# Weight slabs at an offset of 32 bytes instead of 64

### Which function is being tuned?

```python
def peer_ffn(x, w_query, sub_keys, u_tab, v_tab):
    ...
        u = u_tab[idx]
        h = jax.nn.gelu(jnp.einsum('bthkd,btd->bthk', u, xi).astype(jnp.float32), approximate=False)
        w = (gate * h).astype(xi.dtype)
        return jnp.einsum('bthk,bthkd->btd', w, v_tab[idx])
```

### Which lines change?

The offset of the skewed slabs in their slots goes from 16 values (64 bytes) to 8 values (32 bytes). Slots stay at 1088 values. Every place that writes or reads a skewed slab uses the same name, so nothing else changes; slabs at offset 0 stay there.

```diff
 RAW, RING = 4, 3
-SKEW, SLOT = 16, 1088
+SKEW, SLOT = 8, 1088
 AHEAD = RAW + 1
```

### What does the profiler show before the change?

How to read it: one execution, slowest core, us unless ns; L and a number is a source line. 1 busy time by engine, 2 the same in 40 slices (tenths; PEclk the granted TensorE clock), 3 DMA queues, 4 the chain that set the end, 5 groups by cost and what they waited for, 6 DMA issues and landing times. The chain is left out here.

```text
span 2073.3 us, 37782 instructions
## 1 busy us (share of the span) xinstructions
PE 2032.4 (98%) x13979; PEld 1885.0 (91%) x13979; DVE 1600.3 (77%) x2980; ACT 1254.9 (61%) x2707; POOL 1100.5 (53%) x604
## 2 busy tenths in 40 slices
PE   9899999999999999999999999999999999999999
PEld 8789998888999999877998888899999988997888
DVE  7667986677699889666698677768998978467676
ACT  6555577777566665655446777766666655555443
POOL 2207987777677774011697777767777525000000
PEclk9999999999999999999999999999999999999999
DMA  5145665555799999554565555678999966335554
GB/s 173 52 154 169 203 192 183 184 183 183 261 350 366 355 329 332 157 163 127 164 202 178 184 183 184 185 247 314 374 350 353 352 205 191 110 122 173 187 190 153
DMA packets 151095, 451.78 MB, mean 218 GB/s; under 512 B 20720, under 2 KB 25584, under 8 KB 150912
## 3 DMA queue, kind: packets, MB, share of 16 engines
q1 hardware_dynamic: 127936, 381.64, 55.8%
q0 software_dynamic: 22688, 67.72, 8.7%
q10 hardware_dynamic: 288, 0.01, 0.0%
HBM read 439.14 MB, written 9.44 MB: 216 GB/s over the span
## 5 line engine op out<-in xcount | busy, mean ns | idle before, releaser
L250 ACT ACTIVATE hi<-raw 128x1024 fp32r<-128x1024 f32 (+2 forms) x705 | 740.0, 1051 | 486.3 <-DMA raw<-in_peer_v 107.5
L259 POOL TENSOR_TENSOR lo<-raw,hi 128x1024 fp32r<-128x1024 f32 x256 | 619.2, 2430 | 196.5 <-ACT hi L250 194.6
L259 DVE TENSOR_TENSOR lo<-raw,hi 128x1024 fp32r<-128x1024 f32 (+2 forms) x449 | 543.6, 1214 | 187.2 <-ACT hi L250 186.4
L1535 PE MATMUL bank<-pe_middle,hi 128*128 128x384 f32 x2048 | 411.3, 341 | 2.3 <-DVE pe_middle L1864 1.1
L1535 PEld LDWEIGHTS bank<-pe_middle,hi 128*128 128x128 f32 x2048 | 348.5, 189 | 4.2 <-DVE pe_middle L1864 2.1
L1489 PE MATMUL bank<-xx,hi 128*128 128x512 f32 x1176 | 302.6, 396 | 0.0
L1500 PEld LDWEIGHTS bank<-xx,lo 128*128 128x128 f32 x2048 | 269.6, 188 | 13.5
L1500 PE MATMUL bank<-xx,lo 128*128 128x256 f32 x2048 | 280.7, 280 | 0.0
L1540 PE MATMUL bank<-pe_middle,lo 128*128 128x192 f32 x2048 | 266.9, 271 | 0.0
L1540 PEld LDWEIGHTS bank<-pe_middle,lo 128*128 128x128 f32 x2048 | 265.5, 191 | 0.0
L1489 PEld LDWEIGHTS bank<-xx,hi 128*128 128x128 f32 x1176 | 218.1, 189 | 41.2
(11 more groups left out here) (431 smaller groups left out, 3422.0 us busy)
## 6 DMA issues: line engine op xcount, KB each, us to landing
raw<-in_peer_u SPq DMA_DIRECT2D x256, 512.0 KB, 3.6
raw<-in_peer_v SPq DMA_DIRECT2D x256, 512.0 KB, 6.1
raw<-in_w_gate_up SPq DMA_DIRECT2D x44, 512.0 KB, 3.9
raw<-in_w_in SPq DMA_DIRECT2D x34, 512.0 KB, 4.4
raw<-in_gla_w_in SPq DMA_DIRECT2D x24, 512.0 KB, 3.8
raw<-in_w_down SPq DMA_DIRECT2D x22, 512.0 KB, 3.5
raw<-in_w_query SPq DMA_DIRECT2D x16, 512.0 KB, 3.5
pe_aside<-pe_stage SPq DMA_DIRECT2D x32, 256.0 KB, 4.4
```

What stands on the lines that cost most here:

```text
L250: act.activation(k.hi[:, n % RING, at_hi:at_hi + x * e], k.raw[:, n % RAW, 0:x * e], ACT.Copy).then_inc(k.hi_done, 1)
L259: eng.tensor_tensor(k.lo[:, n % RING, at_lo:at_lo + x * e], k.raw[:, n % RAW, 0:x * e], k.hi[:, n % RING, at_hi:at_hi + x * e].bitcast(F32 ...
L1535: pe.matmul(k.bank[V_BANK[c]][:, 0:2 * TD], cols, middle[:, v % MID].rearrange("p s t -> p (s t)"), start=(v == 0), stop=False, skip_group ...
```

### How fast was the old version?

| | before |
|---|---|
| time, median of 3 | 2071.7 us (2070.38 to 2074.11) |
| the profiled execution: time, span | 2075.05 us, 2073.3 us |
| PE busy | 2032.4 us (98%) |
| PEld (weight loads) busy | 1885.0 us (91%) |
| DVE, ACT, POOL busy | 1600.3, 1254.9, 1100.5 us |
| granted TensorE clock, mean | 0.996 of full speed |
| moved by DMA | 451.78 MB, mean 218 GB/s |

### What did the forecast say?

TensorE, 98% busy, was taken to bound the kernel, with only the pitch of loads and products free to move. A term of 0 ns on each of 3456 products left 2073 us, range 2062 to 2108.

### What happened to the run time?

Run time stayed within half a per cent, up by 0.46%.

The changed kernel takes 2084.21 us against 2072.78 us (medians of 5 runs of each): a ratio of 1.0046, 95% interval 1.0034 to 1.0058, so 7 to 12 us slower. The profiled execution took 2086.25 us with a span of 2084.5 us, PE busy for 2048.3 us (98%), at a mean granted clock of 0.993.

A forecast was written before the change was run, and what follows sets the result against it.

The forecast's parts named there:

- the likeliest case: Whole kernel: no change, 2073 us; within 0.2% had chance 0.43, slower by over 0.2% had 0.40, faster 0.17.
- What bounds the kernel there: Skewed slabs' products: TensorE, 98% busy, sets the time, so only the pitch between weight loads and products can move.
- 32 bytes should do what 64 do, and the term is 0 ns: Skewed 256-column products and low halves of 192-column ones: the smaller offset costs 0 ns on each of 3456 products.
- a group in the second block: Group without offset, one 256-column and two 128-column products in 0.34 us: 113 ns per load, speaking against a large offset price.
- The 114 ns: Pitch before the change in what it called the dense expert loop: eight 256-column products in 0.91 us, 114 ns each.
- The way to a slower time: Products at 32 bytes share part of a line with x during a load; some 10 ns each, 35 us, gives 2107 us.
- The 3456: Count of products the offset term was applied to: 2048 + 2 x 704.
- A TensorE that never waits: Assumption in the slower case: TensorE has no waits, so 3456 x 10 ns = 35 us gives 2107 us.
- The gain that was allowed for: 192-column products, 271 ns against 280: if the 9 ns were line wait and left a third, 10 us gained, 2061 us.

### Why was the prediction right about the range and wrong about the likeliest case?

The forecast was 2073 us, no change, with a range of 2062 to 2108 us and 0.40 for slower. The kernel took 2084.2 us: inside the range, but clearly slower.

The main cause of the outcome: 256-column products follow each other more slowly when the weights lie 32 bytes off x's lines of 128 bytes instead of 64. It shows most in the first expert loop of each of the two expert layers, 44 slabs of 24 such products. There the kernel before comes down from 117.9 to 113.3 ns from one product's start to the next, in the middle of the loop (a slab goes from 2.83 to 2.72 us); the changed kernel stays at 118.3 ns (2.84 us). That makes the loop 132.6 us long instead of 129.4 in either layer. The same kind of product elsewhere adds to it: with that loop alone put back to 64 bytes the kernel was still 0.25% slower (0.13 to 0.37%), and the second block's projections took 197.0 us in the changed kernel where they had 195.5; with that loop alone at 32 bytes it was 0.08% slower (-0.02 to 0.18%). Of the 11.2 us between the two profiled executions these places account for 5.6, what comes back behind the loops taken off. Another 2.9 us lie in a stretch where the granted clock fell in the one execution and not in the other, as it also did where the program had not been changed up to there. The rest is in small pieces that no run assigns.

- What bounds the kernel there was read rightly: TensorE is 98% busy, no instruction changed, and only the distance between the starts of products could move.
- The step that failed is "32 bytes should do what 64 do, and the term is 0 ns". It rested on a group in the second block with weights at 0 bytes, which goes through one 256-column product and two 128-column ones in 0.34 us; the prediction read this as 113 ns for each load. From it the prediction took that the offset costs little. It was the wrong witness: 113 ns is the mean of unequal steps, and in its own rows the next product starts 0.17 us behind the 256-column one (1729.69 to 1729.86 us). With the loop's own slabs at 0 bytes a product took 120.0 ns. That the mixed group kept its pace after the change says nothing, since its slabs were not moved.
- The pace before was taken from one place. The 114 ns were read at 251 us, in the first expert loop (the prediction calls it the dense one) and behind the slab where the pace changes; 40 us earlier the same products needed 117.9, and in most slabs of the dense loop behind it (the other 84 of the table) they needed 118 as well. Two paces in one loop, with the same instructions and the same placement, would have told that the fast one is not a given and can be lost.
- The way to a slower time that the prediction named, a dearer 256-column product at 32 bytes, is the one that came, with the wrong size: 10 ns on 3456 products, 35 us. Measured in the loop were 5.0 ns (118.3 - 113.3), on 25 of 44 slabs in each layer: 2 x 25 x 24 x 5 ns = 6.0 us, against 6.4 us from the starts. The 3456 also leave out more than 1600 such products in the projections and the feed-forward layer; the second block's projections alone lost 1.5 us. The reason given for it, that weights and x share part of a line during a load, is not shown.
- "A TensorE that never waits" was wrong in one place, and in the profiled execution that took back over half of this term. Behind the second layer's loop TensorE stood 1.75 + 1.19 us for one-hot tiles from ScalarE, and then its granted clock fell to 1.2 GHz for 3.4 us. In the changed kernel the slower loop comes later, TensorE hardly waits (0.43 us), and the clock stays at 2.4 GHz. With the loop of the second layer alone at 32 bytes the loop took 3.1 us more and the dense loop behind it 4.1 less; the ratio was 1.0002 (0.9990 to 1.0014).
- The gain that was allowed for, through faster 192-column products, did not come: 266.9 us before, 266.7 after.
- The range held because its side for a loss was wide, from a price per product that was twice the measured one. It was not a forecast of what happened.

The Trainium skill says on the page "SBUF — State Buffer", section "A bandwidth-pool intuition that's wrong (but worth ruling out)", that TensorE has a second, independent read port for weight loads. Taken alone, this would let one expect (an inference; the page gives no pace by placement) that the place of the weights does not matter to the moving stream. The traces differ, with 113.3 to 120.0 ns for the same product at four places of the weights, and the measurement decides.

What is not settled: why a distance of 64 bytes allows the fast pace. In the traces with 64 bytes in this loop and x in its old place the pace changes right behind eight products that take 0.1 us longer. These are also there at 32 bytes, without effect, and also with x and weights both moved to the distance of 64, where the pace stayed at 117.9 ns behind them and fell to 113.3 only at the end of the second layer's loop. That such a pause shifts the loads against the stream is argued, not shown; no run moved it. Nor do the parts close exactly: 0.08% and 0.25% add up to 0.33%, and the whole was 0.46% (0.34 to 0.58%) in another set of runs, with a profiled execution at a clock of 0.993 against 0.996.

### What carries over to other kernels?

Where weight loads and products follow each other without a gap, read the pace (the distance of the starts) over a whole loop, by the starts of equal groups, before taking one value for it; here the faster of two paces with the same operands came at one placement only, so two paces are a reason to test the placement. A slab offset is then worth a trial in steps of 32 bytes, judged by the distance of the starts and not by the duration of an instruction, which was 188 ns for a load in the median at 32 and at 64 bytes. And look behind the stretch for the first wait of the bounding engine: what the stretch gains or loses may only lengthen or shorten that wait, as the 3.1 us lost in the second layer's loop here shortened one.

### What did the runs show of the hardware?

- In the first expert loop the same 256-column fp32r product with a load of its own took 120.0 ns at a distance of 0 bytes between weights and x (modulo 128), 118.3 at 32, 117.9 or 113.3 at 64 and 120.0 at 96. With x itself 32 bytes off a line it was 2.88 us / 24 = 120.0 ns at a distance of 32, and 117.9 or 113.3 at 64. The fast pace came at a distance of 64 alone, at both places of x. But the distance is not all: 32 bytes gave two values.
- At a distance of 64 bytes two paces exist, 2.83 and 2.72 us for a slab, each steady for more than a dozen slabs, without any difference in the instructions.
- Waits of 1.75 and 1.19 us within 4 us were followed by 3.4 us at a granted clock of 0.50. In the run with the loop alone at 64 bytes, which had the same waits (1.74 and 1.18 us), the granted clock stayed at 1.00 from 1135 to 1141 us, so the fall does not follow each time.
